# One kernel for two transformer blocks: weights laid out slab by slab, x in feature order, opening and delta-rule steps reordered

### What is the reference?

```python
c_act = silu(c)
mod = c_act @ ada_w[layer] + ada_b[layer]            # 6 vectors of 1024, both layers
h = rmsnorm(x, norm_mix_g[layer]) * (1 + scale_m) + shift_m
# gdn_mixer
proj = h @ w_in                                      # q, k, v, gate, and 16 columns for a, b
qkv = silu(causal_depthwise_conv(qkv, conv_w))
o = chunk_gated_delta_rule(l2norm(q) * 128**-0.5, l2norm(k), v, g, beta)
o = rmsnorm(o, norm_g) * silu(gate)
y = o @ w_out
x = x + gate_m * y
# ... FFN; layer 2: MLA attention, FFN; second block: sliding-window attention with retention,
# memory cross attention, gated convolution, memory cross attention, final norm
k, v = split(rmsnorm_2(mem, c_mem_norm) @ wkv)
```

### Which lines change?

The host lays weights out so that a slab is one contiguous row of 4 KB for each partition, where each row of a slab had been a piece of 512 bytes. x comes already in feature order, in two transfers, so the turning over of x on TensorE and its copies on VectorE are gone. Three per-head vectors and the convolution taps come in one packed transfer in place of four. The memory tokens come first, then one memory slab, then x; the modulation rows have four buffers in place of three while the opening lasts. The sums of squares of x stand in one piece ahead of the memory slabs. In the delta rule the square of a head's output goes to PSUM (B4) in place of SBUF, its column sums stand behind eight filling products, and ScalarE's norm factor stands behind the first copy of the inverse.

```diff
-        adaw.append(A[:, 12:16].rearrange("p (r a) t -> p r (a t)", r=ADA_ROWS))
+        adaw += [A[:, n:n + 4].rearrange("p (r a) t -> p r (a t)", r=ADA_ROWS) for n in (0, 12)]
...
-        def by_cols(w, cols=P):
-            return w.rearrange("(k p) (n c) -> n p k c", p=P, c=cols)
+        def by_cols(name, layer=0, cols=P):
+            return a[name][layer].rearrange("n p (k c) -> n p k c", c=cols)
...
-            sp.dma_start(A[:, 0:8].rearrange("p (t a) c -> p t (a c)", t=TT),
-                         a["x"][0].rearrange("(t p) d -> p t d", p=P)).then_inc(x_in, 16)
             sp.dma_start(A[:, 8:12].rearrange("p (t a) c -> p t (a c)", t=2),
                          a["mem_2"][0].rearrange("(t p) d -> p t d", p=P)).then_inc(mem_in, 16)
+            load_kv(0)
             for j in range(2):
-                load_kv(j)
+                sp.dma_start(xT[:, 4 * j:4 * j + 4].rearrange("p k t -> p (k t)"), a["x"][j]).then_inc(x_in[j], 16)
             load_ada(0)
-            win = a["gdn_w_in"][0]
-            for j in range(2):
-                sp.dma_start(ab_raw[:, 4 * j:4 * j + 4],
-                             win[512 * j:512 * (j + 1), 4 * D:4 * D + 16].rearrange("(k p) c -> p k c", p=P)).then_inc(g["ab_in"], 16)
+            load_kv(1)
+            load_ada(1)
             load_kv(2)
-            load_ada(1)
+            load_ada(2)
+            sp.dma_start(ab_raw.rearrange("p k c -> p (k c)"), a["gdn_w_ab"]).then_inc(g["ab_in"], 16)
             load_kv(3)
             sp.wait_ge(m["mem"], 1)
-            load_ada(2)
+            load_ada(3)
+            load_ada(4)
             load_kv(4)
-            load_ada(3)
+            load_ada(5)
             load_kv(5)
-            load_ada(4)
+            load_ada(6)
+            sp.dma_start(par[:], a["params"]).then_inc(par_in, 16)
             load_kv(6)
-            load_ada(5)
+            load_ada(7)
             load_kv(7)
-            load_ada(6)
-            sp.dma_start(cw[:], a["gdn_conv_w"][0].rearrange("(n p) c -> p n c", p=P)).then_inc(par_in, 16)
-            sp.dma_start(bc8[:, 0, :], a["gdn_a_log"].broadcast_to((P, 8))).then_inc(par_in, 16)
-            sp.dma_start(bc8[:, 1, :], a["gdn_dt_bias"].broadcast_to((P, 8))).then_inc(par_in, 16)
-            sp.dma_start(bc8[:, 2, :], a["e_sink_2"].broadcast_to((P, 8))).then_inc(par_in, 16)
...
             head_slabs(0, range(2))
-            load_ada(7)
...
# TensorE
-            pe.wait_ge(x_in, 16)
-            x_turn(range(KD))
             for n in range(4):
                 memory(0, n)
             pe.wait_ge(x_memt, 8)
-            kv_slabs("m0", (0,))
-            norm_squares(range(4))
-            kv_slabs("m0", (1,))
-            norm_squares(range(4, KD))
-            kv_slabs("m0", range(2, 8))
+            norm_squares(range(KD))
+            kv_slabs("m0", range(8))
...
                 mm.then_inc(g["gram"], 1)
-                if i:
-                    head_squares(i - 1)
                 at = dense(8)
                 if not ahead:
                     kv_units("kv0", 1, 0, 3 * KD)
+                if i:
+                    head_squares(i - 1)
...
                     if n == 1 and i:
                         pe.wait_ge(g["oc"], i)
+                        pe.wait_ge(g["ol"], i)
...
# ScalarE
-            early_copies((0,))
-            squares_of_x(range(4))
-            early_copies((1,))
-            squares_of_x(range(4, KD))
+            squares_of_x(range(KD))
...
-                act.activation(osq, B6[:], ACT.Square).then_inc(g["osq"], 1)
+                act.activation(B4[:], B6[:], ACT.Square).then_inc(g["osq"], 1)
...
                 if i:
                     act.activation(vn, B6[:], ACT.Copy).then_inc(g["oc"], 1)
-                    head_norm(i - 1)
-                copy_sum(1, SLAB0["gdn"] + i * 4 + 3, gs[i % 2])
                 act.wait_ge(g["kds"], 2 * i + 2)
                 scaled_tiles(kdec, B7, lambda t: kdec_by[:, t:t + 1]).then_inc(g["tok"], 1)
+                copy_sum(1, SLAB0["gdn"] + i * 4 + 3, gs[i % 2])
...
                 act.activation(by_parity(Xs), two_banks(0), ACT.Copy).then_inc(g["x"], 1)
+                if i:
+                    head_norm(i - 1)
...
# VectorE
-            for k in range(KD):
-                dve.wait_ge(turned, k + 2)
-                dve.tensor_copy(xT[:, k, :], x_banks[k % 2]).then_inc(x_ready, 1)
...
-            for n in range(4):
+            for n in range(3):
                 ada_sum(n)
...
-            for pair in range(2):
-                first_norm(pair)
+            first_norm(0)
+            ada_sum(3)
+            first_norm(1)
...
-                dve.scalar_tensor_tensor(out=osq, in0=sq[:, i % 2, :], scalar=Q_EPS, in1=osq,
+                dve.scalar_tensor_tensor(out=osq, in0=sq[:, i % 2, :], scalar=Q_EPS, in1=B4[:],
                                          op0=ALU.mult, op1=ALU.add).then_inc(g["osum"], 1)
...
# the host
+def slabs(w, cols=P):
+    w = np.asarray(w)
+    layers, rows, width = w.shape
+    w = w.reshape(layers, rows // P, P, width // cols, cols)
+    return np.ascontiguousarray(w.transpose(0, 3, 2, 1, 4)).reshape(layers, width // cols, P, -1)
...
+        "x": np.ascontiguousarray(x[0].reshape(T, 2, 4, P).transpose(1, 3, 2, 0)).reshape(2, P, -1),
```

More of the change, by code:

```diff
@@ L186, in build @@
         A = sb("A", [P, 18, T])
-        adaw.append(A[:, 12:16].rearrange("p (r a) t -> p r (a t)", r=ADA_ROWS))
+        adaw += [A[:, n:n + 4].rearrange("p (r a) t -> p r (a t)", r=ADA_ROWS) for n in (0, 12)]
         def ada_use(n):
-            return (n % 3, n // 3 + 1) if n < ADA_HEAD else (n % 2, (n - ADA_HEAD) // 2 + 4)
+            return (n % 4, n // 4 + 1) if n < ADA_HEAD else (n % 2, (n - ADA_HEAD) // 2 + 3)
         sq = sb("sq", [P, 2, T])
@@ L224, in build @@
         cols2 = sb("cols2", [P, 2])
-        bc8 = sb("bc8", [P, 3, 8])
-        cw = sb("cw", [P, 24, 4])
+        par = sb("par", [P, 24 * 4 + 3 * 8])
+        cw = par[:, 0:96].rearrange("p (n c) -> p n c", c=4)
+        bc8 = par[:, 96:120].rearrange("p (n h) -> p n h", h=8)
         tok = sb("tok", [P, 5, TT, 8])
@@ L250, in build @@
         rstd, tn = B6, (B4, B5)
-        c_bank, x_banks = mid[:, 3:5].rearrange("p a c -> p (a c)"), (B3, B4)
+        c_bank = mid[:, 3:5].rearrange("p a c -> p (a c)")
         mem_banks = ((B7, SS, B3, B4), (B3, B7, B3, B7))
@@ L301, in build @@
         taken = [sem(f"taken{n}") for n in range(2)]
-        ada_loaded = [sem(f"ada_loaded{n}") for n in range(3)]
+        ada_loaded = [sem(f"ada_loaded{n}") for n in range(4)]
         ada_summed, c_in = sem("ada_summed"), sem("c_in")
         tab_in = sem("tab_in")
-        small_in, x_in, vec_in, par_in, wide_in, mem_in = (
-            sem(n) for n in ("small_in", "x_in", "vec_in", "par_in", "wide_in", "mem_in"))
+        small_in, vec_in, par_in, wide_in, mem_in = (
+            sem(n) for n in ("small_in", "vec_in", "par_in", "wide_in", "mem_in"))
+        x_in = [sem(f"x_in{n}") for n in range(2)]
         turned, turned_out = sem("turned"), sem("turned_out")
         act_own, dve_own, pool_own = sem("act_own"), sem("dve_own"), sem("pool_own")
-        x_ready, sq_ready, ss_done = sem("x_ready"), sem("sq_ready"), sem("ss_done")
+        sq_ready, ss_done = sem("sq_ready"), sem("ss_done")
         sq_summed = sem("sq_summed")
@@ L331, in build @@
         g = {n: sem("g_" + n) for n in (
-            "ab_in", "ab_hi", "ab_lo", "ab_ps", "abT", "ab", "gates", "gsum", "pick", "rowhi", "rowlo", "row", "silu", "sq", "rows", "rk", "kds", "oc", "osum", "dec", "erow", "gram", "ktr",
+            "ab_in", "ab_hi", "ab_lo", "ab_ps", "abT", "ab", "gates", "gsum", "pick", "rowhi", "rowlo", "row", "silu", "sq", "rows", "rk", "kds", "oc", "ol", "osum", "dec", "erow", "gram", "ktr",
             "vtr", "xt", "x", "xq", "p_ps", "p", "xp", "tok", "v", "wt_ps", "wt", "v_ps", "vn", "s_ps", "s", "o_ps", "osq", "oss",
@@ L376, in load_ada @@
                 slot = ada_use(n)[0]
-                if n >= 3:
-                    sp.wait_ge(ada_summed, n - 2 if n < ADA_HEAD else n - 1)
+                if n >= 4:
+                    sp.wait_ge(ada_summed, n - 3 if n < ADA_HEAD else n - 1)
                 of = ADA_ORDER[n] if n < ADA_HEAD else n
@@ L381, in load_ada @@
                 sp.dma_start(adaw[slot], rows[of % ADA_LAYER]).then_inc(ada_loaded[slot], 16)
-            vkv0 = by_cols(a["c_wkv_2"][0])
+            vkv0 = by_cols("c_wkv_2")
             def load_kv(n):
@@ L399, in kv_spill, with residual_loads @@
                              kv_tile[n].rearrange("p (j t) -> p j t", j=2)).then_inc(kv_out, 16)
-            def residual_loads(name, w, kc):
-                v = by_cols(w)
+            def residual_loads(name, v, k0=0, kc=KD):
                 for i in range(KD):
-                    load(SLAB0[name] + i, v[i], kc)
+                    load(SLAB0[name] + i, v[i][:, k0:k0 + kc], kc)
             def ffn_loads(f):
```

(107 more changed lines are left out.)

### What did one profiled run look like?

The page is one execution under the profiler, slowest core; times in us unless marked ns, Lnnn a source line. Parts: engine busy times, 40 slices in busy tenths (PEclk is TensorE's granted clock), DMA queues, the critical chain, the costliest instruction groups (busy, mean ns, idle before and its releaser), DMA issues.

```text
span 2219.4 us, 29338 instructions
## 1 busy us (share of the span) xinstructions
PE 2145.3 (97%) x11944; PEld 1716.0 (77%) x11944; DVE 1142.4 (51%) x1579; ACT 604.6 (27%) x1234; POOL 1215.5 (55%) x687
## 2 busy tenths in 40 slices
PE   7899999999999999999999999999999999999998
PEld 6677777778888887777788888777777878887886
DVE  4665666567467375554431322477765365345332
ACT  4434543332112023342320201422332230002113
POOL 5433333368778676333566666554445276657663
PEclk9999999999999999999999999999999999999999
DMA  8523322246465453111333333322214133333331
GB/s 272 182 68 93 99 68 87 77 147 207 139 208 176 159 180 104 53 51 52 110 99 101 95 95 93 98 78 74 67 59 122 39 114 96 95 94 95 105 105 67
DMA packets 366019, 239.88 MB, mean 108 GB/s; under 512 B 11351, under 2 KB 350653, under 8 KB 365758
## 3 DMA queue, kind: packets, MB, share of 16 engines
q1 hardware_dynamic: 364268, 234.07, 34.8%
q10 hardware_dynamic: 1618, 3.94, 0.5%
HBM read 233.79 MB, written 4.19 MB: 107 GB/s over the span
## 4 chain that ended last, share of the span: by engine, by line
PE 87%; DVE 4%; ACT 4%; POOL 2%; DMA 1%; issue 1%; SPq 1%; ACTq 0%; DVEq 0%; POOLq 0%
PE bank L611 16%; PE bank L613 16%; PE bank L612 16%; PE bank L834 6%; PE bank L630 3%; PE bank L632 3%; PE bank L631 3%; PE mid L921 2%; PE mid L1432 1%; POOL wL L570 1%; PE bank L647 1%; PE bank L648 1%; PE bank L649 1%; PE bank L888 1%; PE mid L655 1%; DVE A L2341 1%
## 5 line engine op out<-in xcount | busy, mean ns | idle before, releaser
L568 POOL TENSOR_SCALAR wH<-stage 128x1024 fp32r<-128x1024 f32 (+1 forms) x340 | 388.6, 1143 | 948.8 <-PE bank L613 256.3
L570 POOL TENSOR_TENSOR wL<-stage,wH 128x1024 fp32r<-128x1024 f32 (+1 forms) x340 | 827.8, 2435 | 28.4
L611 PE MATMUL bank<-hH,wH 128*128 128x512 f32 x944 | 368.6, 390 | 0.6 <-DVE A L2188 0.3
L613 PE MATMUL bank<-hH,wL 128*128 128x512 f32 x944 | 367.4, 389 | 0.0
L612 PE MATMUL bank<-hL,wH 128*128 128x512 f32 x944 | 367.3, 389 | 0.0
L611 PE MATMUL bank<-RA,wH 128*128 128x512 f32 (+1 forms) x756 | 274.7, 363 | 6.8 <-DVE RA L2202 3.0
L612 PE MATMUL bank<-RA,wH 128*128 128x512 f32 (+1 forms) x756 | 272.8, 361 | 0.0
L613 PE MATMUL bank<-RA,wL 128*128 128x512 f32 (+1 forms) x756 | 272.7, 361 | 0.0
L611 PEld LDWEIGHTS bank<-hH,wH 128*128 128x128 f32 x944 | 177.2, 188 | 39.7 <-issue 3.2
L613 PEld LDWEIGHTS bank<-hH,wL 128*128 128x128 f32 x944 | 177.2, 188 | 37.0
L612 PEld LDWEIGHTS bank<-hL,wH 128*128 128x128 f32 x944 | 177.3, 188 | 36.7 <-issue 0.2
(11 more groups left out here) (422 smaller groups left out, 3564.4 us busy)
## 6 DMA issues: line engine op xcount, KB each, us to landing
WIDE<-in_ada_t SPq DMA_DIRECT2D x46, 1024.0 KB, 6.3
stage<-in_ffn_w_gate SPq DMA_DIRECT2D x44, 512.0 KB, 3.9
stage<-in_ffn_w_up SPq DMA_DIRECT2D x44, 512.0 KB, 4.0
stage<-in_c_wkv SPq DMA_DIRECT2D x32, 512.0 KB, 3.9
stage<-in_gdn_w_in SPq DMA_DIRECT2D x32, 512.0 KB, 4.1
stage<-in_ffn_w_down SPq DMA_DIRECT2D x32, 512.0 KB, 3.6
stage<-in_o_w_in SPq DMA_DIRECT2D x32, 512.0 KB, 4.0
stage<-in_e_w_in SPq DMA_DIRECT2D x26, 512.0 KB, 3.8
```

The costliest lines, as they stand in the source:

```text
L568: pool.tensor_scalar(high[:, 0:n], raw[:, 0:n], 1.0, 0.0, ALU.mult, ALU.add).then_inc(w_high, 1)
L570: pool.tensor_tensor(low[:, 0:n], raw[:, 0:n], high[:, 0:n].bitcast(F32), ALU.subtract).then_inc(w_split, 1)
L611: pe.matmul(bank[:, 0:n], h[:, k, c], xh[:, k, :], start=first and k == 0, stop=False)
L613: mm = pe.matmul(bank[:, 0:n], l[:, k, c], xh[:, k, :], start=False, stop=last and k == kc - 1)
```

### How fast was the old version?

| what | value |
|---|---|
| time, median of 3 (lowest, highest) | 2220.09 us (2219.2, 2221.39) |
| the profiled execution: its own time, span | 2221.26 us, 2219.4 us |
| TensorE busy | 2145.3 us, 97% |
| VectorE, ScalarE, GpSimd busy | 51%, 27%, 55% |
| TensorE busy from 0 to 20, 20 to 40, 40 to 60, 60 to 80 us | 13.56, 15.18, 17.85, 16.47 us |
| granted clock in the same stretches | 1.00, 0.91, 1.00, 0.83 |
| share of the weight queue's packets over the 16 engines | 34.8% of the span |

### What was expected?

TensorE does nearly all work in order, so time is won only where it idles on the path: 2220 - 6 (opening) - 9 (heads) = 2205 us, 8 times in 10 between 2197 and 2213.

### Did it help?

New time over old: 0.988, so faster.

| | before | changed |
|---|---|---|
| time, median of 4 runs (lowest, highest) | 2219.91 us (2219.20, 2221.39) | 2193.64 us (2192.19, 2194.55) |
| ratio, 95% interval | | 0.988 (0.9863 to 0.9897) |
| span of the profiled execution | 2219.4 us | 2190.4 us |

The medians differ by 26.3 us, the two profiled executions by 29.0 us: that of the changed kernel was the fastest of its four. Why they do is not shown, so differences of this size in a single profile mean nothing.

The account below looks back on a forecast made before the run.

Parts of the forecast that it names:

- the opening: Before the first delta-rule pair: the pair begins at 54 to 61 in place of 63.5; 6 us taken off.
- the delta rule's heads: In seven heads TensorE waits 9.8 us in sum for the output's sum of squares; 9 us taken off.
- waits that might open: In the heads: under 1 us left for waits that open on the inverse chain.
- the square in PSUM: Heads: VectorE's sum took 2.79 us, a neighbour with one operand in PSUM 0.68; part of the 9 us.
- the eight products in front of the sums: Heads: TensorE has eight products to do before it asks for the sum; part of the 9 us.
- The step that failed: Opening: transfer sets its end; about 16.3 MiB at 310 to 350 GB/s is 49 to 55 us, plus start and split.
- that reordering: Opening: all squares first and four modulation transfers ahead might starve the memory weights, ending at some 2226 us; slower 0.03.
- The held queue: Opening: one small parameter transfer held the queue 5.03 us; with one packed transfer that hold goes.
- the forecast 4 to 5: Opening: the first memory product's start comes some 4 to 5 us earlier, with memory tokens first and x not turned over.
- Elsewhere: Outside opening and heads: the laid-out weights change little, since the transfers there are not the limit.

### Why was the prediction right in its direction and wrong in its size?

The kernel became 26.3 us faster; 15 had been forecast, with a range that ended at 2197 us. Both places that the forecast named, the opening and the delta rule's heads, were the right ones, and both were sized too small. In the heads a term of the sum was too small; in the opening the limit itself was the wrong one.

**The main cause.** In the profiled executions the delta rule's heads gave 16.5 us of 29.0. ScalarE's square of a head's output moved from SBUF to PSUM, so that VectorE's sum of it (one operand in SBUF, one in PSUM) no longer stands still behind GpSimd's split: 0.69 us in place of 2.79. With the square alone put back in SBUF the kernel took 2201.2 us in place of 2193.6, and the sum 2.81 us, so 7.6 us hang on that place alone. Nearly all of the gain outside the heads is the opening, 10 to 13 us by the profile taken, and its largest single step is that the memory tokens are fetched ahead of x: with x alone put back first the kernel took 2200.8 us.

**Heads: forecast 9 us, measured 13.6 between the first and the last head's key products, and 2.9 more up to the delta rule's output.** The forecast took the 9.8 us of TensorE's waits for the column sums, less 1 for waits that might open. None opened: TensorE's idle time between the two marks fell from 12.5 to 1.1 us. Two terms were left out. One is this row of the kernel before (us in total, times, longest; L1767 is ScalarE's first copy of the inverse):

```profile
PE mid L921 <- ACT inv L1767: 2.1, 6, 0.4
```

In the kernel before, ScalarE sat idle 1.86 us in one head until the column sums came, and only then went on to that copy; so these six waits hung on the column sums too, and they are gone. The other is TensorE's busy time, which fell by 2.2 us. In the 2.9 us behind the last mark, 1.7 are busy time, at a granted clock of 1.00 in place of 0.92.

The forecast also gave two reasons for the 9 us, the square in PSUM and the eight products in front of the sums. Only the first is needed: with the sums put back ahead of the products the kernel took 2193.8 us, the same as changed. With the square put back in SBUF and the products kept, the heads still gained 5.9 us on the kernel before, so the new order hides a part where the collision is there; how much of that is the sums' place and how much ScalarE's was not separated. Why VectorE's sum was slow the forecast did not say; it read the 2.79 beside the 0.68 of a neighbour with one operand in PSUM. The GpSimd line at the same time is the reason by the trace: in all seven heads the sum starts 0.1 us behind the start of a subtraction of GpSimd and ends 0.55 us behind its end, and in the last head, with both operands in SBUF but no subtraction beside it, it took 0.69. The Trainium skill names such a pair of instructions as contending, in "SBUF — State Buffer", section "Who interferes with whom".

**Opening: forecast 6 us, measured 11 at the first delta-rule product and 13 at the end of its pair.** The step that failed is the one that let transfer set the end of the opening: 16.3 MiB of weights and inputs at 310 to 350 GB/s, and on top of that the start and a split, so that the pair would begin at 54 to 61 us. It began at 52.3. The rate was not what was wrong with it: the changed kernel moved 335 GB/s over its first 52 us. But the transfers had slack where it counts. From 40 to 52.3 us they moved only 242 GB/s, from 48 to 49 us nothing, and GpSimd took up the first delta-rule weights without a wait for them. What set the end is a chain of steps that begins with the memory tokens, here from the chain of the work that ended last in the changed kernel (start, length):

```profile
2.07 5.29 DMA A<-in_mem
...
18.03 7.71 PE mid L764 x16
...
28.77 1.06 POOL wH L562
...
40.17 4.99 DMA stage<-in_c_wkv
45.23 1.05 POOL wH L562
```

The tokens land, their norm and the sums of squares of x follow, the first memory products give buffers free, GpSimd goes on splitting, and a split gives free the staging buffer into which the last memory slab is fetched. Only two transfers stand in this chain, of 5.3 and 5.0 us. Two runs bear this out. With x alone put back ahead of the tokens, the bytes in front of the pair are the same, and the first delta-rule product came at 58.8 us; the rate from 20 to 40 us fell to 294 GB/s with it, so there the rate followed the chain. With the sums of squares alone put back between the memory slabs, the transfers moved 378 GB/s from 20 to 40 us, as in the changed kernel (379), and the product came at 57.1.

Nor was the rate in the kernel before, 309 GB/s in that stretch at a busy share of 0.90, a ceiling, although the forecast took its 310 to 350 from there: the same program moved 412 GB/s from 5 to 10 us. Larger pieces are not what raised it to 379: with the weights in rows of 512 bytes again it was 366, and the kernel took 2194.4 us.

In the kernel before, the chain was longer. GpSimd's splits waited 3.44 and 4.26 us for TensorE to give buffers free, because sums of squares stood between the slabs, and one small parameter transfer then held the queue. Put back between the slabs, the sums alone cost 3.2 us. The forecast had that reordering down as a risk, and it was a gain.

The other parts of that step held in the main. The held queue was real (5.35 us again when the four parameter transfers were put back), and was worth 2.4 us. The memory tokens came earlier by 5.4 us and TensorE's first work behind their norm by 4.8, inside the forecast 4 to 5; but that work is now the sums of squares, and the first memory product itself starts 2.3 us later than before, at 25.17. Put back alone, the tokens' lead cost 7.2, more than its own length.

A smaller term was not forecast: the first delta-rule pair took 9.1 us in place of 10.8. TensorE had waited 5.7 us ahead of it in the kernel before, and over the pair's first 3.5 us the granted clock was 0.50, the lower of its two levels (1.2 of 2.4 GHz); without the wait it was 1.00 over the whole pair.

**Elsewhere: forecast nothing, and nothing was found.** From the delta rule's output on, the two kernels took the same time within 0.5 us (1796.1 and 1796.6), although the weights come in a fifth of the packets. Other profiles of the same work lie between 1794.7 and 1798.7, so a change of some 4 us there would not be seen.

### What carries over to other kernels?

Where GpSimd works through SBUF all the time, look for VectorE operations of the same shape with different durations: those with both tensors in SBUF may be standing still behind it, and with one operand in PSUM the reordering of the work around them may not be needed (putting the square back cost 7.6 us here, putting the column sums back nothing). A transfer rate seen in a stretch is not a ceiling until it is known that the queue had something to send; follow the buffers back to the engine that frees them. Bytes over a rate give the end of a stretch only where the chain of waits runs through the transfers. In an opening, fetch first what starts the longest chain of small steps.

### What did the runs show of the hardware?

- A VectorE operation on 128x512 floats took 0.69 us with one tensor in PSUM beside a GpSimd subtraction, 0.69 us with both in SBUF and GpSimd idle, and 2.79 to 2.83 us with both in SBUF behind a GpSimd subtraction of 2.4 us. It ended 0.55 us behind GpSimd's end each time, so by then it had about a fifth of its own 0.69 us behind it, at most (an estimate from the two durations): it was held until then, not slowed throughout.
- Five times as many packets for the same bytes (361491 against 69139) changed the time by 0.8 us, less than the spread of the runs. The opening's rate was 366 GB/s with them and 354 to 379 GB/s in three profiles without them.
- The issue right behind a transfer in pieces of 16 bytes took 5.03 and 5.35 us in the two kernels that have one; the next issue, of the same form, took 0.43 in both.
